# TensorE's overflow branch in a mixture-of-experts stage: one comparison with a prefetch hint, and the turn ahead of it written out

### What is the reference?

```python
def hierarchical_moe(xn, w_group, b_group, w_expert, b_expert, w1, w3, w2):
    ...
    combine = jnp.sum(jax.nn.one_hot(expert_id, N_EXPERTS, dtype=jnp.float32)
                      * w_top[..., None], axis=1).astype(t.dtype)   # two experts a token
    out = jnp.zeros_like(t)
    for e in range(N_EXPERTS):                                      # 32 experts
        hid = jax.nn.silu(t @ w1[e]) * (t @ w3[e])                  # 2048 -> 512
        out = out + combine[:, e:e + 1] * (hid @ w2[e])             # 512 -> 2048
    return out.reshape(shape)
```

### Which lines change?

TensorE's loop over the first half makes three turns in place of four, and the fourth turn is written out behind it. The value of `most` is read between them, and there the place of a branch hint is marked, so that the branch after the written-out turn is announced two pairs ahead. Two `If`s with opposite conditions, one after the other, become one comparison that goes to one of two blocks; both end in a jump to a common block. What the blocks compute is unchanged, and so are the other engines' programs.

```diff
             gather(main, 0)
-            turns(main, moe_in, 0, TURNS // 2)
+            only_pe = bass.OrderedEngineSet([mybir.EngineType.PE])
+            turns(main, moe_in, 0, TURNS // 2 - 1)
             count = nc.tensor.value_load(most[0:1, 0:1], min_val=0, max_val=S)
-            with nc.tensor.If(count > SLOTS):
+            ahead = nc.tensor.mark_branch_hint_location()
+            experts(main, moe_in, TURNS // 2 - 1, 0, False)
+            experts(main, moe_in, TURNS // 2 - 1, 1, False)
+            nc.tensor.br_lt(count, SLOTS + 1, on_true="pe_one_pass", on_false="pe_more_passes").branch_hint(ahead)
+            with nc.body("pe_more_passes", valid_engines=only_pe):
                 turns(main, moe_in, TURNS // 2, TURNS - 1)
                 experts(main, moe_in, TURNS - 1, 0, False)
                 experts(main, moe_in, TURNS - 1, 1, True)
...
                 gate_head()
-            with nc.tensor.If(count < SLOTS + 1):
+                nc.tensor.br("pe_passes_done")
+            with nc.body("pe_one_pass", valid_engines=only_pe):
                 turns(main, moe_in, TURNS // 2, TURNS - 1)
                 experts(main, moe_in, TURNS - 1, 0, False)
                 experts(main, moe_in, TURNS - 1, 1, True, gate_head)
+                nc.tensor.br("pe_passes_done")
+            nc.switch_bb("pe_passes_done")
```

### Where does the old version spend its time?

The page is one execution under the profiler, slowest core; times in us unless marked ns, Lnnn a source line. Parts: engine busy times, 40 slices in busy tenths (PEclk is TensorE's granted clock), DMA queues, the critical chain, the costliest instruction groups (busy, mean ns, idle before and its releaser), DMA issues.

```text
span 1503.0 us, 21498 instructions
## 1 busy us (share of the span) xinstructions
PE 1472.0 (98%) x8994; PEld 883.8 (59%) x8994; DVE 520.3 (35%) x912; ACT 198.0 (13%) x369; POOL 46.4 (3%) x59
## 2 busy tenths in 40 slices
PE   7999999999999999999999998999999999998998
PEld 3444899984446565665665664655655655654443
DVE  7668777775013022022012012012012111111774
ACT  2110211100013001011011011011011011010310
POOL 0008300000000000000000000000000000000000
PEclk9999999999999999999999999999999999999999
DMA  9565334555527999999999999999999999999630
GB/s 361 175 211 203 149 141 143 215 200 200 220 78 289 428 427 428 428 428 430 428 429 428 429 429 426 428 426 429 428 428 429 427 430 428 427 426 424 263 140 28
DMA packets 44223, 499.15 MB, mean 332 GB/s; under 512 B 4840, under 2 KB 7048, under 8 KB 8840
## 3 DMA queue, kind: packets, MB, share of 16 engines
q1 hardware_dynamic: 41184, 492.85, 79.2%
q10 hardware_dynamic: 2984, 5.52, 1.4%
HBM read 494.68 MB, written 3.67 MB: 332 GB/s over the span
## 4 chain that ended last, share of the span: by engine, by line
PE 89%; DMA 9%; DVE 1%; issue 1%; ACT 0%; SPq 0%; DVEq 0%; ACTq 0%
PE ps L1676 23%; PE ps L1697 15%; PE ps L1498 10%; PE ps L1436 10%; PE ps L1630 8%; PE ps L1550 7%; PE ps L1769 6%; PE ps L1658 6%; DMA xa<-in_moe 4%; DMA ring<-in_moe 4%; PE ps L1359 1%; PE ps L1305 0%; PE ps L1686 0%; DMA ring<-in_w_qkv 0%; PE ps L1375 0%
## 5 line engine op out<-in xcount | busy, mean ns | idle before, releaser
L1676 PE MATMUL ps<-ring,xa 128*64 128x256 f32 x3584 | 394.9, 381 | 5.3 <-DMA ring<-in_moe 4.8
L1676 PEld LDWEIGHTS ps<-ring,xa 128*64 128x64 f32 x3584 | 255.5, 137 | 138.9 <-DMA ring<-in_moe 7.8
L1697 PE MATMUL ps<-ring,work 128*64 128x512 f32 x896 | 196.2, 594 | 1.5 <-DMA ring<-in_moe 1.0
L1205 DVE TENSOR_TENSOR h<-ps,h 128x512 f32<-128x512 f32 x128 | 88.5, 692 | 248.2 <-PE ps L1658 248.2
L1198 DVE TENSOR_TENSOR work<-ps,work 128x256 f32<-128x256 f32 x32 | 13.6, 425 | 428.3 <-PE ps L1676 428.3
L1697 PEld LDWEIGHTS ps<-ring,work 128*64 128x64 f32 x896 | 63.1, 137 | 122.5 <-issue 118.1
L1630 PE MATMUL ps<-work,xn 128*128 128x128 f32 x1024 | 120.9, 276 | 0.0
L1630 PEld LDWEIGHTS ps<-work,xn 128*128 128x128 f32 x1024 | 116.8, 192 | 6.2 <-issue 6.2
L1658 PE MATMUL ps<-bias,work 128*128 128x512 f32 x256 | 114.8, 599 | 0.0
L1550 PE MATMUL ps<-ring 128*128 128x512 f32 x256 | 111.9, 593 | 0.0
L1498 PE MATMUL ps<-ring 128*128 128x128 f32 x768 | 95.2, 275 | 0.0
(11 more groups left out here) (245 smaller groups left out, 1000.8 us busy)
## 6 DMA issues: line engine op xcount, KB each, us to landing
ring<-in_moe SPq DMA_DIRECT2D x168, 2048.0 KB, 25.2
xa<-in_moe SPq DMA_DIRECT2D x24, 2048.0 KB, 28.3
ring<-in_w_qkv SPq DMA_DIRECT2D x24, 1024.0 KB, 7.2
ring<-in_w_bcu SPq DMA_DIRECT2D x24, 1024.0 KB, 4.8
ring<-in_wo SPq DMA_DIRECT2D x16, 1024.0 KB, 4.8
ring<-in_gate SPq DMA_DIRECT2D x16, 1024.0 KB, 18.9
xa<-in_xT SPq DMA_DIRECT2D x4, 512.0 KB, 8.4
h<-in_x SPq DMA_DIRECT2D x2, 1024.0 KB, 10.7
```

The source lines that it names most:

```text
L1205: nc.vector.tensor_tensor(hb, ps[:, (c + 2) % 4, :], hb, ALU.add).then_inc(s["add"], 1)
L1676: m = nc.tensor.matmul(ps[SLOTS * half:SLOTS * (half + 1), 2 + 2 * e + w, 0:SUB], xg[:, k, SLOTS * e:SLOTS * (e + 1)], rows[:, kk, SUB * h ...
L1697: m = nc.tensor.matmul(ps[SLOTS * e:SLOTS * (e + 1), 4 + c, :], hidT[:, e, k % 2, SLOTS * (k // 2):SLOTS * (k // 2 + 1)], rows[e][:, k, :] ...
```

### How fast was the old version?

| what | value |
|---|---|
| median of 3 runs | 1504.7 us (1504.03 to 1505.03) |
| the profiled execution's own time | 1504.69 us |
| its span in the trace | 1503.0 us |
| TensorE (PE) busy | 1472.0 us, 98% |
| VectorE (DVE) busy | 520.3 us, 35% |
| ScalarE (ACT) busy | 198.0 us, 13% |
| DMA | 499.15 MB, mean 332 GB/s |
| mean granted clock of TensorE | 0.996 of full speed |

### What was expected?

The prediction took the single stream of weights, with full DMA engines, as the bound: TensorE's 7.5 us would turn into waiting, sum 0 with some tenths for code fetches, giving 1504.5 us, range 1503.3 to 1505.8.

### What happened to the run time?

The kernel needs nearly the same time, 0.13% more.

The changed kernel takes 1506.11 us (median of 20 runs, 1505.03 to 1507.1) against 1504.07 us (20 runs, 1503.07 to 1505.03): 2.0 us more, ratio 1.0013, 95% interval 1.0007 to 1.0019. The difference is small but clear, and it lies outside the range of the prediction, on the slower side. The profiled execution took 1506.13 us with a span of 1504.4 us, against 1504.69 and 1503.0; the profiled execution of before was one of the longer of its twenty, so the two traces show 1.4 of the 2.0 us.

What follows compares the result with a forecast made beforehand.

Steps and rivals of the forecast that it cites:

- The place and size of TensorE's gap: Between the eighth and ninth pair of experts, 929.15 to 934.71 us: 5.56 us idle, 7.5 us with slower transposes and products.
- most of the 7.5 us would be given back to TensorE: Between the eighth and ninth pair: 5.56 + 0.46 + 1.50 = 7.5 us, most of it expected back for TensorE.
- none of it would reach the end: TensorE's regained 7.5 us would become 7.5 us more waiting for weights; the 126 us behind the last weights stay untouched.
- a new gap: At 815 us, where the loop leaves after the third turn, a fetch gap may stand; slack absorbs it.
- TensorE would meet the stream three to four pairs earlier: TensorE waits for weights from the thirteenth pair on; with 7.5 us back it would do so three to four pairs earlier.
- the last weights would land at about 1377 us as before: End of the weight stream: last landing stays at about 1377 us, since the DMA engines are full throughout.
- a sum of 0 with some tenths for code fetches: Whole kernel: the change's effects on the time add to 0, with some tenths of a us for fetching code.
- the DMA engines are full at 426 to 429 GB/s from 500 to 1377 us: Weight stream, gap included: a pair's 24 MiB takes 58.8 us at 428 GB/s, against 56.7 us of TensorE.
- The strongest way to slower: Written-out turn or far branch target stalls TensorE some 20 us, beyond slack of about 16: 1508.5 us; slower had chance 0.08.

### Why was the prediction wrong?

The main cause: the change writes out a turn of TensorE's loop, and the code of that turn has to be fetched. It comes in blocks of 16 KB, 48 in place of 40, over the DMA engines that bring the expert weights, and the weights are the bound there. Each block makes the engine that carries it about 1.5 us late, the engines take turns over eight, and the weights are complete only with the latest engine, so each eighth block moves the end: there was one such block more, and the last waited-for weights landed at 1378.81 us in place of 1377.40. With the written-out turn alone, the branch left as it was, the kernel took 1506.27 us against 1503.79 of the kernel before: the whole loss. With the branch alone it took 1504.28 us, no difference. With all turns written out, 72 blocks, it took 1510.98 us, 7.2 us more.

The forecast was 1504.5 us, within 1503.3 to 1505.8, with a chance of 0.86 for a change within 0.2%. The measured ratio of 1.0013 is within 0.2%, but the time of 1506.11 us is outside the range. Point by point:

- **The place and size of TensorE's gap: right.** 5.56 us of idle time stood between the eighth and the ninth pair, 7.5 us with the slower products behind it.
- **That most of the 7.5 us would be given back to TensorE: wrong.** The gap is still 4.26 us and TensorE gained 1.4. The prefetch hint two pairs ahead did not show: a block of code is still fetched at 930.2 us, behind the last product of the eighth pair (done at 929.0). With the turn written out but two `If`s and no hint the gap was 4.2 us, with the single comparison alone and the hint directly ahead of it 5.1. So the one comparison is worth 0.5 us where it was tried alone, and the whole 1.3 us come without it, from the written-out turn with the load of `most` ahead of it; which of those two it is stays open. With two turns written out and the hint four pairs ahead there was no gap at all, and the kernel took 1506.5 us.
- **That none of it would reach the end: right, and shown.** With TensorE's branch left out the gap was gone (0.5 us of such idle time was left, within the ninth pair), and the kernel took 1504.3 us against 1503.79. The waits for weights grew from 6.9 to 12.9 us instead. Nor did a new gap open where the loop now ends: from 815 to 872 us TensorE is busy for 57.00 of 57.00 us.
- **That TensorE would meet the stream three to four pairs earlier: it was two,** since TensorE gained 1.4 us in place of 7.5.
- **That the last weights would land at about 1377 us as before, for a sum of 0 with some tenths for code fetches: this is the step that failed.** They landed at 1378.8, and the term for the code was 1.4 to 2.0 us. I took the 428 GB/s of the full stream as a property of all 16 DMA engines together; by that rate eight blocks are 0.13 MB and 0.3 us. But a transfer of weights is complete only when the slowest of its 16 parts has landed, and a block of code makes one part late and leaves the others. Each eighth block came to the part that was already last, and the stream slipped by about 1.5 us each time. One more such block is 1.4 us in the traces (1378.81 against 1377.40), 2.0 us in the medians. The fastest engine, meanwhile, finished at 1372.3 us in both.
- **That the DMA engines are full at 426 to 429 GB/s from 500 to 1377 us, the gap included: true, and misleading.** The mean share of 16 engines does not show that eight of them are late. From 815 to 930 us it read 429 before and 427 after, which looks like nothing.
- **The strongest way to slower was put in the wrong place.** I looked for a stall of TensorE beyond its slack of some 16 us. TensorE had that slack; the DMA engines had none, and the same code cost its time there.

The Trainium skill, in "Runtime: NRT & Kernel Launch", section "Instruction fetch mechanics", says that instructions are refilled in 16 KiB blocks of 256 over a DMA queue that the sequencer drives itself, and that crossing a block is one DMA tail-bump, "mostly hidden". The trace agrees with the block size (each of the 40 packets of TensorE's code before, and of the 48 after, has 16,384 bytes), and TensorE did not stall on these fetches inside the written-out turn; with a saturated stream beside them they were not hidden from the weights, and there the measured 1.5 us at each eighth block decides.

The Trainium skill, in "DMA: Bandwidth & Descriptors", section "Why a DMA increments its semaphore by 16 and not by 1", says that the engines of one DMA finish independently and that only the full 16 means that all data landed. The trace agrees: 16 landings for each transfer, 5.1 us apart at the end of the stream before and 6.5 after, and TensorE starts 0.14 us after the last of them.

Two things stay open. The trace doesn't name the engine of a packet; that TensorE's code goes round over eight engines is read from the landings, where eight blocks in a row move eight different parts, and the ninth the part of the first again. And why a block costs its engine about 1.5 us is not shown: a code packet is on its way for 1.07 us (median from 480 to 1380 us), and a packet of weights of the same 16,384 bytes for 0.61. My own further forecast, that a second written-out turn would cost another 1.4 us, also missed: only 53 blocks were fetched in place of 56, and the next eighth block came at 1411 us, behind the weights (1506.5 us against 1503.94). That miss speaks for counting blocks rather than turns, and the kernel with all turns written out, 7.2 us slower with 72 blocks, rules out a fixed price for having written-out turns.

### What carries over to other kernels?

Where a stream of DMA is the bound, ask of each change what else it puts on the same engines, code included, and price that on the slowest engine, not at the mean rate: here eight 16 KB blocks cost 1.4 to 2.0 us, and their bytes said 0.3. Unrolling was not free here though the unrolled engine had slack, and folding two loops into one (33 blocks in place of 40) gave 1.4 us back against its twin with two loops. When the mean GB/s is flat and the end still moves, compare the first and the last of a transfer's landings: the first stayed at 1372.3 us, the last one moved.

### What did the runs show of the hardware?

- A turn of TensorE's loop is fetched once and then repeated without any fetch: no packet of code between 556 and 932 us in the kernel before, while three more turns run. Written out, the fourth turn fetched 7 blocks of 16 KB from 815 to 930 us.
- One block of code delays one of the 16 parts of the weight transfers by about 1.5 us, and eight blocks in a row delay eight different parts: with all turns written out, packets 53 to 60 moved parts that lay 5.83 to 8.04 us behind the first to 7.37 to 9.61 us.
- The lag is hardly made good while the queue is full: in none of the eight traces did the spread shrink by more than 0.34 us from one transfer to the next. The spread between the first and the last part of a transfer was 2.15 us at 493 us and 5.1 at 1377 us before, and 11.2 us with all turns written out.
- A branch hint given two pairs (114 us) ahead, with 7 blocks of straight code in between, left a gap of 4.26 us; a written-out turn with two `If`s and no hint left 4.20. With two turns written out and the hint four pairs ahead there was no gap; what closed it is open.
